# Normalising the second token tile of a convolution layer between the output blocks of the first, with its deviation taken on another engine

## Time and profile before

| | us |
|---|---|
| median of 3 runs | 2801.7 (2801.55 to 2870.01) |
| the profiled execution, time | 2802.76 |
| its span, slowest core | 2801.2 |
| spans of the 8 cores | 2782.3 to 2801.2 |
| TensorE busy in the span | 2324.0 (83%) |
| VectorE busy | 1392.5 (50%) |
| ScalarE busy | 1065.6 (38%) |
| GpSimd busy | 444.7 (16%) |
| share of TensorE in the chain that ended last | 66% |

### The profile page before, as it was taken

The page is one execution under the profiler, slowest core; times in us unless marked ns, Lnnn a source line. Parts: engine busy times, 40 slices in busy tenths (PEclk is TensorE's granted clock), DMA queues, the critical chain, the costliest instruction groups (busy, mean ns, idle before and its releaser), DMA issues.

```text
span 2801.2 us, 67578 instructions; the slowest of 8 cores (2782.3 to 2801.2 us)
## 1 busy us (share of the span) xinstructions
PE 2324.0 (83%) x28766; PEld 1533.8 (55%) x28766; DVE 1392.5 (50%) x2465; ACT 1065.6 (38%) x2095; POOL 444.7 (16%) x478
## 2 busy tenths in 40 slices
PE   6969997666888597899876689998889987667899
PEld 4726654565365465465446635666546545663566
DVE  5844356454637765434744545315543475454531
ACT  3453154355331045323444543214542344454321
POOL 1100022211215500000331121100000033112100
PEclk9979998888799898899888969999889988786999
DMA  9578135700394472651662027536265158202721
GB/s 159 95 116 126 25 62 90 114 4 17 58 133 90 120 143 31 92 90 16 106 97 43 4 48 103 79 75 130 31 93 91 16 92 114 40 4 47 105 36 42
DMA packets 172231, 208.28 MB, mean 74 GB/s; under 512 B 12028, under 2 KB 137212, under 8 KB 171011
## 3 DMA queue, kind: packets, MB, share of 16 engines
q0 software_dynamic: 151312, 170.40, 40.2%
q1 hardware_dynamic: 20627, 33.55, 3.9%
HBM read 353.08 MB, written 16.58 MB: 132 GB/s over the span
## 4 chain that ended last, share of the span: by engine, by line
PE 66%; DVE 10%; issue 8%; DMA 7%; ACT 6%; SPq 1%; POOL 1%; DVEq 0%; ACTq 0%; POOLq 0%
PE pp L609 14%; PE pp L625 14%; PE pp L820 9%; PE pp L470 4%; PE pp L438 4%; DMA ring<-w_in 3%; PE pp L1080 2%; PE pp L727 2%; DMA AR<-swkv 2%; PE pp L764 2%; PE pp L749 1%; PE pp L559 1%; DMA ring<-w_k 1%; PE pp L735 1%; PE pp L378 1%
## 5 line engine op out<-in xcount | busy, mean ns | idle before, releaser
L609 PE MATMUL pp<-AR,ring 128*128 128x320 bf16 (+2 forms) x3072 | 466.3, 315 | 17.1 <-DMA ring<-w_in 16.0
L625 PE MATMUL pp<-AR 128*128 128x384 bf16 (+2 forms) x3072 | 476.2, 315 | 0.0
L820 PE MATMUL pp<-AR 64*64 64x64 bf16 x13200 | 316.0, 205 | 166.6 <-issue 115.0
L609 PEld LDWEIGHTS pp<-AR,ring 128*128 128x128 bf16 x3072 | 303.6, 99 | 179.4 <-issue 26.9
L820 PEld LDWEIGHTS pp<-AR 64*64 64x64 bf16 x13200 | 291.6, 121 | 186.5 <-issue 184.4
L625 PEld LDWEIGHTS pp<-AR 128*128 128x128 bf16 x3072 | 302.9, 99 | 158.3
L1905 DVE TENSOR_TENSOR AR<-pp,AR 128x384 bf16<-128x384 f32 (+2 forms) x384 | 199.9, 522 | 264.7 <-ACT AR L1359 264.4
L1204 ACT ACTIVATE sq<-hT 128x384 bf16<-128x384 f32 (+2 forms) x240 | 110.1, 490 | 520.6 <-DVE hT L1911 428.8
L1359 ACT ACTIVATE AR<-pp 128x384 f32<-128x384 f32 (+2 forms) x384 | 177.5, 462 | 303.3 <-PE pp L609 274.1
L2146 DVE TENSOR_TENSOR AR<-pp,AR 128x512 bf16<-128x512 f32 x165 | 111.3, 690 | 180.4 <-PE pp L820 176.2
L1911 DVE TENSOR_TENSOR hT<-pp,hT 128x384 f32<-128x384 f32 (+2 forms) x96 | 50.0, 521 | 288.9 <-PE pp L625 288.6
(11 more groups left out here) (291 smaller groups left out, 3544.6 us busy)
## 6 DMA issues: line engine op xcount, KB each, us to landing
AR<-w_out POOLq DMA_DIRECT2D x48, 1024.0 KB, 19.1
ring<-w_in POOLq DMA_DIRECT2D x48, 1024.0 KB, 11.5
ring<-w_pw POOLq DMA_DIRECT2D x24, 512.0 KB, 7.7
ring<-w_k POOLq DMA_DIRECT2D x12, 1024.0 KB, 9.8
ring<-w_r POOLq DMA_DIRECT2D x12, 1024.0 KB, 10.5
ring<-w_v POOLq DMA_DIRECT2D x12, 1024.0 KB, 9.3
AR<-xp SPq DMA_DIRECT2D x15, 512.0 KB, 7.6
y_p<-AR SPq DMA_DIRECT2D x15, 512.0 KB, 11.3
```

Of the source, the lines that this page charges most:

```text
L609: m = e.matmul(ps[b][:, 0:n], wt[:, k, fi * 128:(fi + 1) * 128], hnb[:, k, c0:c0 + n], k == 0, k == 7)
L625: m = e.matmul(ps[b][:, 0:n], wo[:, f, o * 128:(o + 1) * 128], hid[t][:, f, 0:n], f == 0, f == 31)
L820: m = e.matmul(ps[bank][q, j * 64:(j + 1) * 64], l[q, j, :], r[q, j, :], pi == 0, pi == len(pairs) - 1)
```

```diff
@@ first_four, TensorE @@
-                    elif 1 <= k < 5:
-                        back(1, 3 + k)
+                    elif t == 1 and 1 <= k < 4:
+                        back(1, 4 + k)
@@ last_four, TensorE @@
                     if t == 0:
                         back(1, o - 4)
+                        if o == 7:
+                            back(1, 4)
@@ ScalarE @@
-                if k == 4:
+                if k == 3:
                     stats(1)
-            table(SET_LE)
-            rstd(1)
-            table(SET_SI)
@@ norm, VectorE @@
-                w.wait_ge(*at("cla.c_rstd", g, t))
+                w.wait_ge(*at("cla.c_rstd" if t == 0 else "cp.c_rstd", g, t))
@@ VectorE @@
-            var(1)
-            for k in range(11):
-                if k < 8:
-                    norm(1, k)
-                if 3 <= k < 11:
-                    res(0, k - 3)
-                if k in (5, 7):
-                    h_ev(1, k - 4)
+                if k == 5:
+                    var(1)
+            w.wait_ge(*at("cld.c_var", g, 1))
+            w.on(e.tensor_scalar(lrstd[:, 1, 0:160], lrstd[:, 1, 0:160], LN_EPS, None, ALU.add)).then_inc(*sig("cld.c_veps", g))
+            norm(1, 0)
+            norm(1, 1)
+            for o in range(4):
+                res(0, o)
+            norm(1, 2)
+            norm(1, 3)
+            h_ev(1, 1)
+            res(0, 4)
+            norm(1, 4)
+            res(0, 5)
+            norm(1, 5)
+            h_ev(1, 3)
+            res(0, 6)
+            norm(1, 6)
+            res(0, 7)
+            norm(1, 7)
             h_ev(1, 5)
             h_ev(1, 7)
@@ GpSimd @@
+            w.wait_ge(*at("cld.c_veps", g))
+            e.tensor_tensor(out=lrstd[:, 1, 0:160], in0=lrstd[:, 1, 0:160], in1=mhalf[:].to_broadcast([128, 160]), op=ALU.pow).then_inc(*sig("cp.c_rstd", g, 1))
             w.wait_ge(*at("c_si", g, 1, 7))
```

More of the change, by code:

```diff
@@ L182, in program @@
     blk1 = sb("blk1", [128, 128], BF16)
+    mhalf = sb("mhalf", [128, 1], F32)
     identf = sb("identf", [128, 128], F32)
@@ L1679, in setup @@
             w.on(e.memset(gtail[:], 0.0))
+            w.on(e.memset(mhalf[:], -0.5))
             w.on(e.memset(blk1[:], 0.0)).then_inc(*sig("kd.k_b0"))
```

## The result

The kernel became slightly slower: 2813.06 us against 2801.7 us, a ratio of 1.0045 with a 95% interval of 1.0027 to 1.0063, which is 12.6 us of 2801.7. The profiled execution has a span of 2813.0 us on its slowest core; core 2, which the earlier trace rows show, went from 2801.2 to 2810.5 us. The ratios here leave out executions in which one die ran at a lower clock; some medians of the experiments hold such executions, so their ratios are what is compared, and a ratio is turned into a time by multiplying it with 2801.7 us.

A forecast was written before the change was run, and what follows sets the result against it. Latency was taken to bound the stretch between the tiles: 20.9 us saved per group, about 1 us more on TensorE, 1.8 us lost to the power, about 20 us in each of three groups, 60 in all: 2742 us, range 2728 to 2760.

The forecast's parts named there:

- What bounds the stretch before: Between the second pointwise product's two tiles: latency, a ring across three engines once per output block; 31.6 us per group.
- What the new order leaves: Between the two tiles, VectorE's own work sets the stretch: 11.7 us at most, about 10.7 where instructions overlap, per group.
- The gain from a TensorE that stays busy: Tile 1's first matmuls: TensorE stays busy, so they save about 1 us more per group.
- Nothing behind the stretch takes the gain back: Behind the stretch: order of work unchanged, weight loads released by the same matmuls, so the gain stays.
- The price of the power: Power on GpSimd, 160 columns: plain operation about 0.35 us, ten times that allowed, 3.5 us, losing 1.8.
- What hides of it: About 1.7 us of the power on GpSimd are hidden behind the last SiLU of tile 0.
- The way to the other side: A power of some 23 us holds VectorE as long as the old ring: 2803 us; slower by over 2%, chance 0.02.

The follow-up runs named there:

- power alone: Against the kernel before: old order kept, only tile 1's deviation moved from ScalarE to the power on GpSimd; ratio 1.0211, 2860.8 us.

## Why the prediction was wrong

The prediction was 2742 us, with a range of 2728 to 2760; the kernel took 2813.06 us, slower by a ratio of 1.0045 (1.0027 to 1.0063).

The main cause is the power of -0.5 on GpSimd, and the step of the prediction that failed is its price: 3.5 us were allowed for it, and it took 26.07 us. It takes that long for 128 x 160 values, and VectorE, which needs the result for tile 1's first normalisation, does nothing meanwhile; the four residual sums stand behind it in VectorE's order, and TensorE, whose next output block needs the bank that the first sum frees, waits 25.0 us in each of the three groups. With a product in place of the power, and nothing else changed, that wait was 0.32 us and the kernel took 2737.0 us (ratio 0.9769 to the kernel before).

- **What bounds the stretch before: right.** It was called bound by latency, a ring of waits over TensorE, ScalarE and VectorE once per output block. With the new order alone, the deviation left on ScalarE, the stretch between tile 0's first four blocks and tile 1's shrank in the second group from 31.94 to 12.63 us, and the kernel took 2749.6 us (ratio 0.9814).
- **What the new order leaves: right, slightly high.** VectorE's own work was summed to about 10.7 us. With the product the stretch took 9.7 us in each group, and VectorE was busy for 9.38 us of it.
- **The gain from a TensorE that stays busy: about right on average, but not by a steady clock.** About 1 us per group was put down for tile 1's first four blocks. By the table below they took 8.14 us on average before and 6.58 us with the product, 1.6 us less, of which some 0.3 to 0.4 us is one of the four times that TensorE brings a block back from the layout of the convolution there, which the new order moved elsewhere. The granted clock (1.00 is 2.4 GHz) of the stretch ahead was 1.00 in all three groups with the product, against 0.60 to 0.66 before. Yet in tile 1's first blocks themselves it was 0.76, 1.00 and 0.76, although TensorE had not waited for more than 2.40 us at a time since the stretch began; why it fell in two groups and not in the other is open.
- **Nothing behind the stretch takes the gain back: not settled.** The times don't contradict it, the waits for input weights do in part; the figures stand below the table.
- **The price of the power: wrong, and this step decided.** A plain operation on 160 columns was put at 0.35 us from a product of 512 columns in 1.06 us, and ten times that, 3.5 us, was allowed. The plain product measured 0.45 us in one group and 0.67 us in the other two, up to twice the scaled value. The power measured 26.07 us, 39 to 58 times the product, and its price is 0.163 us per column: with half the columns raised to the power it took 13.13 us, and the kernel 2775.4 us (ratio 0.9906). The factor of ten came from no row. The Trainium skill, "GPSIMD Engine Reference", section 3.1, gives about 2.6 cycles per element for an elementwise `tensor_tensor` addition there, and about 12 where a loop branches on the data. An estimate from the first of these at that page's 1.2 GHz is 160 x 2.6 / 1.2 = 0.35 us, against the 0.45 to 0.67 us that the product measured; the power is no such operation.
- **What hides of it: about right.** 1.7 us were said to lie behind the last SiLU of tile 0. Against the 0.32 us that TensorE waits with the product, the power added 25.02 - 0.32 = 24.7 of its 26.07 us, so 1.4 us were hidden.
- **The way to the other side: named, and priced almost right.** A power of some 23 us was said to eat the whole gain, with a chance of 0.02 for slower by over 2%. The measured loss of 12.6 us over three groups is 4.2 us each, and halving the power's columns made it 12.9 us shorter and the kernel 39 us faster, one for one in each group; so the kernel breaks even at 26.07 - 4.2 = about 22 us (20 to 24 by the interval of the loss). The mechanism was seen and its price was not known, yet the range ended at 2760 us. With a term that no row priced, the range should have reached the time of this rival.

The three groups of core 2, each from the end of tile 0's first four blocks to the start of tile 1's (the stretch), and then tile 1's first four blocks, in us:

| kernel | stretch | tile 1's first blocks | sum |
|---|---|---|---|
| before | 31.61, 31.94, 31.93 | 7.69, 8.19, 8.53 | 119.9 |
| after the change | 36.90, 37.11, 36.73 | 7.07, 7.03, 7.08 | 131.9 |
| product in place of the power | 9.69, 9.68, 9.69 | 7.07, 5.60, 7.08 | 48.8 |
| new order alone | 13.89, 12.63, 13.97 | 5.60, 5.60, 5.61 | 57.3 |
| power alone | 52.85, 52.70, 52.27 | 7.99, 8.08, 7.69 | 181.6 |

The sum closes with the measured terms. Per group the order gives 22.1 us in the stretch and 1.6 us behind it. The power takes 24.7 us as a wait. After this wait TensorE's blocks are slower at first: eight matmuls of 384 columns took 2.72 us behind the 25.02 us, and 1.46 us in the same place with the product. That costs 2.5 us in the stretch and 0.5 us behind it. Together this is 22.1 + 1.6 - 24.7 - 2.5 - 0.5 = -4.0 us, and -4.2 us were measured.

For the other kernels the table gives 71 us gained with the product (the ratio gives 65, by its interval 59 to 71), 63 us gained with the new order alone (52, interval 40 to 64) and 62 us lost with the power alone (59, interval 51 to 68). All lie within the intervals, so no loss behind the stretch is shown by the times. There is a sign of one in the traces: the waits of the MLP's matmuls for input weights, averaged over the eight cores, were 10.6 us in the kernel before, 9.1 us after the change and 9.2 us with the power alone, but 17.4 us with the product and 16.8 us with the new order alone. So some 7 us of the gain may go into these transfers once the stretch is short; no run tested it.

## What to carry to other kernels

Before an operation is moved to another engine, price that very operation on that engine; a product beside it in the trace says nothing of a power, which was 39 to 58 times dearer here. A change that mixes a new order with a new engine is best tried as two kernels: here the order alone was 52 us faster and the moved operation alone 59 us slower, and together they looked like almost nothing. Where VectorE works strictly in order, a slow result should not stand ahead of work that doesn't need it, since all four residual sums, and TensorE behind them, waited for a value that none of them reads. An order with these sums ahead of the first normalisation was not run.

## What was not expected of the hardware

- The power on GpSimd takes 0.163 us per column of 128 float32 values, 26.07 us for 160 and 13.13 us for 80, nearly without a fixed part. A product of 160 columns of the same types takes 0.45 to 0.67 us.
- On ScalarE, the logarithm and the exponential over the same 160 columns, with the table load ahead of them, took 2.00 us, and the load behind them 1.28 us more. The Trainium skill, "ScalarE: Activation LUTs", section "What ACT_TABLE_LOAD costs", states about 1283 ns for a load, with which this trace agrees at 1.28 us, and about 1380 ns more for a drain at each switch, which it doesn't bear out here: the activation behind the load starts 1092.42 - 1091.13 = 1.29 us after the load does. The measurement decides. The whole way over ScalarE, two loads and two activations, made the stretch 2.9 to 4.3 us longer per group than the product on GpSimd did (12.63 to 13.97 us against 9.7), and the power could have saved no more than that.
